# Moving three of the six raw/low weight buffers of a fused two-model kernel from the top of SBUF down beside the other three

## The chip, the cores and the metric

The kernel runs on one NeuronCore of one Trainium2 chip. The metric is the device time of one execution in microseconds (us), median of the runs. The engines are TensorE (PE; its weight loads are listed as PEld), VectorE (DVE), ScalarE (ACT), GpSimd (POOL) and SyncE (SP), which issues most transfers. SBUF has 128 partitions; an address below is a byte offset inside a partition.

## The reference, cut to what matters

Everything is float32; 256 tokens of width 1024 pass through eleven groups of matrix products.

```python
for i in range(2):                       # first model
    h = h + 0.5 * swiglu(rmsnorm(h), ffn1_w_in[i], ffn1_w_out[i])      # 1024 -> 2 x 2816 -> 1024
    h = h + (short_conv_mixer if i == 0 else dilated_attention_mixer)(rmsnorm(h))
    h = h + 0.5 * swiglu(rmsnorm(h), ffn2_w_in[i], ffn2_w_out[i])
# second model
h = h + gate_m * hybrid_mixer(xm)        # retention and gated delta rule, 1024 -> 8200 -> 1024
h = h + gate_f * hierarchical_moe(xf)    # 16 experts of width 512, two of one group per token
out = rmsnorm(h) * norm_out_w
```

## The kernel before, in words

**Units.** All large weights stream through SBUF in 320 units of 128 x 2048 float32 (8,192 bytes a partition). The stages and their first units (`U0`) are: ffn0 0, conv 33, conv_out 45, ffn1 49, ffn2 82, att 115, att_out 151, ffn3 155, mix 188, mix_out 220, moe 224. Unit `u` is brought by two transfers from SP into `raw[u % 6]` (`load_unit`, L363). ACT copies it, rounded to the type float32r, into `hi[u % 4]` (`round_unit`, L398). DVE writes the difference of the two into `lo[u % 6]` (`split_unit`, L404), which lies on the same bytes as `raw[u % 6]`. A product of two float32 matrices is then three products of float32r parts (`product`, L469 to L471): high by high, high by low and low by high.

```python
def unit_slot(i):
    with ExitStack() as sc:
        raw.append(sb(f"raw{i}", [P, UNIT], F32, sc))
    lo.append(sb(f"lo{i}", [P, UNIT], F32R))
def unit_parts(u):
    return hi[u % SPLIT][:, :], lo[u % RAW][:, :]
```

The number `u % 6` is called the unit's slot below. SP may load unit `u` once unit `u - 6` has been used by PE (semaphore `pair_used`).

**How PE uses a unit.** In a trace row `ps<-a,b`, `a` is the moving operand and `b` the stationary one, loaded ahead of it. `xT` holds the normalized, turned activations, high and low parts (16,384 bytes a partition).
- Gate/up units of the four feed-forward (FFN) stages (`gate_up`, L942 and L944): weights stationary, `xT` moving; 16 products of 512 columns with `hi` alternate with 16 of 256 columns with `lo`.
- Output units (`out_unit`): stationary parts of the hidden activations (`ffn_hhi`, `ffn_hlo`), moving `hi`, `lo`, `hi` in turn; 24 products of 512 columns. conv_out, att_out and mix_out do the same with other stationary tiles.
- `feat_unit` (conv and the first part of mix): weights stationary, `xT` moving, 48 products of 256 columns.
- `tok_unit` (attention): moving `hi` and `lo`, 24 products of 512 columns; the stationary operand is every second token of `xT`.
- `early_units` (the first two units of a stage): stationary `xT`, moving weights, 256 columns.
- mix (`chunk_half`) and the split experts of moe: stationary parts of activations side by side in SBUF, moving weights, 512 columns. Experts with few tokens are not split: PE reads `raw` itself (L3355, L3369).

In an FFN stage the order is: two early units, then for each of ten hidden steps two gate/up units, and an output unit after most steps; three units make one such step, so two steps use all six slots. All 320 units run in number order, and nothing in the program's order depends on where a buffer lies.

**The SBUF map.** Tensors are allocated in the order of the calls, bottom up. From the program's memory map, as byte offsets:

| tensor | before |
|---|---|
| hi0 to hi3 | 8,320 to 41,087 |
| raw/lo slots 0, 1, 2 | 41,088; 49,280; 57,472 |
| xT (moe: xT_plain) | 65,664 |
| w16 (moe: e_in, e_plain) | 82,048 |
| stage memory (FFN, conv, att, mix and moe tiles share it) | 98,432 to 193,023 |
| raw/lo slots 3, 4, 5 | 193,024; 201,216; 209,408 |
| h, ident and small tables | from 217,600 |

Of the kernel before, what the change touches and what calls it, by code (L numbers as in the profile page):

```python
# [46 lines left out]
RAW = 6  # L47
# [44 lines left out]
def build(nc, a, out):  # L92
    with ExitStack() as ctx:
# [46 lines left out]
        def sb(name, shape, dt=F32, scope=ctx):  # L140
            return scope.enter_context(nc.sbuf_tensor(name, shape, dt))
# [5 lines left out]
        def unit_slot(i):  # L147
            with ExitStack() as sc:
                raw.append(sb(f"raw{i}", [P, UNIT], F32, sc))
            lo.append(sb(f"lo{i}", [P, UNIT], F32R))  # L150

        for i in range(RAW // 2):
            unit_slot(i)
        with ExitStack() as sc:
            xT_plain = sb("xT_plain", [P, KT, 2, T], F32, sc)
# [179 lines left out]
            sb("below_gate_row", [P, GATE_ROW_AT // 4], F32, sc)  # L335
            gate_row = sb("gate_row", [P, 2, D], F32, sc)
        sb("stage_home", [P, STAGE // 4])
        for i in range(RAW // 2, RAW):
            unit_slot(i)
        h = sb("h", [P, TT, D])  # L340
        ident = sb("ident", [P, P])
        ones = sb("ones", [P, P])
# [3453 lines left out]
```

## Time and profile before

| what | value |
|---|---|
| time, median of 3 runs | 1770.33 us (1769.58 to 1771.99) |
| span of the profiled execution | 1768.5 us |
| PE busy | 1743.6 us, 99% of the span |
| DVE, ACT, POOL busy | 67%, 52%, 7% |
| transfers | 382.65 MB, mean 216 GB/s |

The span runs from the first to the last instruction of one profiled execution. For that execution the page gives its span and no other time; the median of the runs lies 1.8 us above this span. A busy PE is one whose pipeline holds some product; how fast the products follow each other is seen only from the length of a stretch with a known number of them.

### The profile page before, as it was taken

What the parts mean: (1) busy time and instruction counts of PE and PEld (TensorE: products, weight loads), DVE (VectorE), ACT (ScalarE), POOL (GpSimd) and SP (SyncE); (2) the same over time, 40 slices, a digit from 0 to 9 for tenths busy, and PEclk for the clock granted to TensorE, in tenths of its full rate; (3) what the DMA queues carried; (4) which work ended last, traced back from release to release, by engine and by line L of the source; (5) the groups of instructions that cost most, each with busy time, mean ns of one, the idle gap of its engine ahead of it and who ended that gap; (6) DMA issues with size and microseconds to landing.
All of it is one profiled execution on the core that took longest, in us unless ns stands there. A gap on an engine that the chain in (4) does not pass through costs nothing. (4 is left out here: it accounts for less than half of the span.)

```text
span 1768.5 us, 24969 instructions
## 1 busy us (share of the span) xinstructions
PE 1743.6 (99%) x10018; PEld 1441.8 (82%) x10018; DVE 1180.9 (67%) x1446; ACT 918.2 (52%) x1166; POOL 125.2 (7%) x129
## 2 busy tenths in 40 slices
PE   9999999999999999999999999999999999999997
PEld 8888999888888888888888888898888876655765
DVE  5876666777665556665685777689955682533768
ACT  5544544544465445454476544566445552433675
POOL 3000000000000000000040000010400012101210
PEclk9999999999999999999999999999999999999999
DMA  9987555878566655555563878554433558899896
GB/s 308 319 254 233 166 172 168 274 240 260 160 190 188 190 188 187 172 185 188 170 115 108 271 242 255 181 183 134 139 120 119 168 187 294 310 340 351 316 381 229
DMA packets 333714, 382.65 MB, mean 216 GB/s; under 512 B 17011, under 2 KB 242729, under 8 KB 333600
## 3 DMA queue, kind: packets, MB, share of 16 engines
q1 hardware_dynamic: 325732, 366.04, 63.6%
q0 software_dynamic: 7488, 14.86, 3.5%
q8 instruction: 79, 1.29, 0.3%
q14 instruction: 35, 0.29, 0.1%
q10 hardware_dynamic: 380, 0.18, 0.0%
HBM read 379.05 MB, written 10.62 MB: 220 GB/s over the span
## 5 line engine op out<-in xcount | busy, mean ns | idle before, releaser
L404 DVE TENSOR_TENSOR lo<-raw,hi 128x2048 fp32r<-128x2048 f32 x274 | 625.1, 2296 | 164.0 <-ACT hi L398 163.8
L398 ACT ACTIVATE hi<-raw 128x2048 fp32r<-128x2048 f32 x274 | 520.5, 1912 | 87.2 <-PE ps L471 56.8
L942 PE MATMUL ps<-xT,hi 128*128 128x512 f32 x1280 | 449.9, 395 | 0.0
L944 PE MATMUL ps<-xT,lo 128*128 128x256 f32 x1280 | 357.6, 279 | 0.0
L469 PE MATMUL ps<-hi,xT 128*128 128x512 f32 (+1 forms) x816 | 306.3, 375 | 3.5 <-DVE xT L678 1.5
L470 PE MATMUL ps<-lo,xT 128*128 128x512 f32 (+1 forms) x816 | 299.0, 366 | 0.0
L471 PE MATMUL ps<-hi,xT 128*128 128x512 f32 (+1 forms) x816 | 298.5, 366 | 0.0
L942 PEld LDWEIGHTS ps<-xT,hi 128*128 128x128 f32 x1280 | 240.1, 188 | 56.6
L944 PEld LDWEIGHTS ps<-xT,lo 128*128 128x128 f32 x1280 | 241.2, 188 | 1.3
L469 PEld LDWEIGHTS ps<-hi,xT 128*128 128x128 f32 x816 | 155.2, 190 | 33.5 <-issue 5.4
L471 PEld LDWEIGHTS ps<-hi,xT 128*128 128x128 f32 x816 | 155.2, 190 | 25.2
L470 PEld LDWEIGHTS ps<-lo,xT 128*128 128x128 f32 x816 | 155.4, 190 | 22.6
L808 ACT ACTIVATE ffn_sum<-ps 128x512 f32<-128x512 f32 x80 | 47.7, 596 | 222.2 <-PE ps L944 222.2
L469 PE MATMUL ps<-hi,ffn_hhi 128*128 128x512 f32 x352 | 139.8, 397 | 0.0
L471 PE MATMUL ps<-hi,ffn_hlo 128*128 128x512 f32 x352 | 137.8, 392 | 0.0
L470 PE MATMUL ps<-lo,ffn_hhi 128*128 128x512 f32 x352 | 137.7, 391 | 0.0
L882 DVE TENSOR_TENSOR ffn_sum<-ps,ffn_sum 128x512 f32<-128x512 f32 x80 | 55.1, 688 | 66.9 <-ACT ffn_sum L808 66.9
L471 PEld LDWEIGHTS ps<-hi,ffn_hlo 128*128 128x128 f32 x352 | 66.1, 188 | 14.9
L469 PEld LDWEIGHTS ps<-hi,ffn_hhi 128*128 128x128 f32 x352 | 66.1, 188 | 14.0
L470 PEld LDWEIGHTS ps<-lo,ffn_hhi 128*128 128x128 f32 x352 | 66.2, 188 | 12.3
L1263 POOL DMA_DIRECT2D bt<-bias_by_distance x16 | 12.2, 759 | 864.5 <-DVE amax L1494 864.5
L469 PE MATMUL ps<-xT,hi 128*128 128x256 f32 x256 | 72.7, 284 | 0.0
(504 smaller groups left out, 2304.5 us busy)
## 6 DMA issues: line engine op xcount, KB each, us to landing
raw<-in_ffn_w_in SPq DMA_DIRECT2D x174, 512.0 KB, 5.0
raw<-in_ffn_w_out SPq DMA_DIRECT2D x88, 512.0 KB, 4.3
raw<-in_attn_w_qkv SPq DMA_DIRECT2D x72, 512.0 KB, 4.2
raw<-in_w_in SPq DMA_DIRECT2D x64, 512.0 KB, 4.5
raw<-in_w_gate SPq DMA_DIRECT2D x64, 512.0 KB, 4.9
raw<-in_w_up SPq DMA_DIRECT2D x64, 512.0 KB, 6.2
raw<-in_w_down SPq DMA_DIRECT2D x64, 512.0 KB, 5.9
modraw<-in_mod_w SPq DMA_DIRECT2D x48, 512.0 KB, 6.6
```

Source lines behind the costliest of these rows:

```text
L398: nc.scalar.activation(hi[u % SPLIT][:, :], raw[u % RAW][:, :], ACT.Copy).then_inc(S("hi_ready"), 1)
L404: nc.vector.tensor_tensor(lo[u % RAW][:, :], raw[u % RAW][:, :], hi[u % SPLIT][:, :].bitcast(F32), ALU.subtract).then_inc(S("lo_ready"), 1)
L469: nc.tensor.matmul(dst, w_hi, x_hi, start=start, stop=False, skip_group_check=True)
L470: nc.tensor.matmul(dst, w_hi, x_lo, start=False, stop=False, skip_group_check=True)
L471: return nc.tensor.matmul(dst, w_lo, x_hi, start=False, stop=stop, skip_group_check=True)
L808: nc.scalar.activation(m["sum"][ft][:, :, :], ps[:, GU[ft][0]:GU[ft][1] + 1, T:2 * T], ACT.Copy).then_inc(S("gu_part"), 1)
L882: nc.vector.tensor_tensor(whole, ps[:, GU[ft][0]:GU[ft][1] + 1, 0:T], whole, ALU.add).then_inc(S("gu_sum"), 1)
L942: nc.tensor.matmul(ps[:, GU[ft][g], :], w_hi[:, k, g, :], xT[:, k, :, :], start=k == 0, stop=False, skip_group_check=True)
L944: last = nc.tensor.matmul(ps[:, GU[ft][g], 0:T], w_lo[:, k, g, :], xT_hi[:, k, :], start=False, stop=k == KT - 1, skip_group_check=True)
L1263: pool.dma_start(bt[hd % 4][:, 1:4, :], same).then_inc(S(f"bias_tile{hd % 4}"), 16)
```

## The change

All six slots are allocated at the bottom, and `xT` behind them. Slots 3, 4 and 5 move from the end of the stage memory to right behind slot 2.

```diff
-        for i in range(RAW // 2):
+        for i in range(RAW):
             unit_slot(i)
         with ExitStack() as sc:
             xT_plain = sb("xT_plain", [P, KT, 2, T], F32, sc)
...
         sb("stage_home", [P, STAGE // 4])
-        for i in range(RAW // 2, RAW):
-            unit_slot(i)
         h = sb("h", [P, TT, D])
```

By the same rule of allocation the map becomes: hi0 to hi3 as before; slots 0, 1, 2 as before; slots 3, 4, 5 at 65,664, 73,856 and 82,048; xT at 90,240; w16 at 106,624; stage memory at 123,008; h and what follows it at 217,600 as before. Slots 3 to 5 and the tensors from xT to the end of the stage memory change places; xT, w16 and the stage memory go up by 24,576 bytes. No instruction, wait, queue or size changes.

## Rows read from the trace of the kernel before

**Rows 1.** The page: busy time, share of the span and instructions by engine.

```profile
PE 1743.6 (99%) x10018; PEld 1441.8 (82%) x10018; DVE 1180.9 (67%) x1446; ACT 918.2 (52%) x1166; POOL 125.2 (7%) x129
```

**Rows 2.** Windows of conv, units 38 and 39: start:end, length, PE busy, clock, DMA, GB/s.

```profile
234.51:240.27 5.76, 5.76 (x50) 1.00 0.56 182
240.27:245.99 5.72, 5.72 (x50) 1.00 0.55 183
```

**Rows 3.** Windows of attention: units 129 and 134.

```profile
754.62:760.12 5.50, 5.50 (x25) 1.00 0.62 192
...
783.17:788.77 5.60, 5.60 (x25) 1.00 0.60 187
```

**Rows 4.** PE's timeline where unit 88 of ffn2 ends and unit 89 begins.

```profile
527.48 0.28 PE L944 MATMUL ps<-xT,lo 128*128 128x256 f32 x1
527.60 0.40 PE L469 MATMUL ps<-hi,ffn_hhi 128*128 128x512 f32 x1
```

**Rows 5.** Windows of two hidden steps of ffn2, units 87 to 92.

```profile
516.39:522.00 5.61, 5.61 (x33) 1.00 0.55 187
522.00:527.60 5.60, 5.60 (x34) 1.00 0.63 187
527.60:533.14 5.55, 5.55 (x26) 1.00 0.62 176
533.14:538.69 5.55, 5.55 (x33) 1.00 0.60 205
538.69:544.24 5.55, 5.55 (x34) 1.00 0.69 189
544.24:549.69 5.45, 5.45 (x26) 1.00 0.70 193
```

**Rows 6.** Windows of ffn0 (units 13, 14) and ffn3 (units 163, 164).

```profile
88.37:93.88 5.50, 5.50 (x26) 1.00 0.78 225
93.88:99.52 5.64, 5.64 (x33) 1.00 0.93 307
```

```profile
1006.17:1011.81 5.64, 5.64 (x33) 1.00 0.78 253
1011.81:1017.46 5.65, 5.65 (x34) 1.00 1.00 296
```

**Rows 7.** Windows of two hidden steps (six units): ffn0, ffn1, ffn2, ffn3.

```profile
93.88:127.42 33.54, 33.54 (x177) 1.00 0.85 260
377.27:410.57 33.30, 33.30 (x177) 1.00 0.82 253
516.39:549.69 33.30, 33.30 (x177) 1.00 0.63 189
1006.17:1039.67 33.49, 33.49 (x177) 1.00 0.82 251
```

**Rows 8.** Windows of the two early units: ffn1 (slots 1, 2), ffn2 (slots 4, 5).

```profile
297.65:310.03 12.37, 12.37 (x105) 1.00 0.47 137
487.15:499.29 12.14, 12.14 (x105) 1.00 0.46 138
```

**Rows 9.** Windows of conv_out unit 45 (slot 3) and att_out unit 152 (slot 2).

```profile
274.70:280.25 5.54, 5.54 (x26) 1.00 0.68 189
```

```profile
942.66:948.10 5.44, 5.44 (x25) 1.00 0.67 192
```

**Rows 10.** Windows of moe units 284 (slot 2) and 286 (slot 4), 12 products each.

```profile
1651.21:1653.94 2.73, 2.73 (x13) 1.00 1.00 338
...
1657.16:1659.97 2.80, 2.80 (x13) 1.00 0.98 357
```

**Rows 11.** Windows of the stages mix with mix_out, and moe: all engines.

```profile
1146.70:1415.90 269.20, 267.34 (x1861) 228.35 (x1861) 202.48 (x288) 148.05 (x207) 26.54 (x22) 1.00 0.45 146
1415.90:1768.50 352.60, 333.56 (x1563) 223.74 (x1561) 201.08 (x232) 174.20 (x201) 59.11 (x45) 0.98 0.84 301
```

**Rows 12.** Window of 15 us in moe: length, PE busy, clock, DMA, GB/s.

```profile
1625.00:1640.00 15.00, 11.80 (x46) 0.77 0.91 353
```

## The prediction

> **What bounds the kernel now.** I read the page's busy times first. PE holds work for 99% of the span, DVE for 67% and ACT for 52% [rows 1]. So the end is set by PE nearly everywhere, and what counts is how fast its products follow each other, which busy shares don't tell. For that I cut PE's timeline at the first product of each unit (the tile names change there, as from `xT,lo` to `hi,ffn_hhi` in [rows 4]) and read windows from one cut to the next. One window is then the PE time of one unit, with a known number of products; the clock in these rows is 1.00, so it explains no difference between them. The instruction count of a window takes in one or two products that overlap its edges.
>
> The reader is to compare units that do the same work from different slots. In conv, a unit in slot 2 takes 5.76 us and the next one, in slot 3, 5.72, at 182 and 183 GB/s of transfers [rows 2]. In attention slot 3 takes 5.50 and slot 2 takes 5.60 [rows 3]. In ffn2 the output unit takes 5.55 in slot 5 and 5.45 in slot 2, the gate/up units 5.61 and 5.60 in slots 3 and 4, 5.55 and 5.55 in slots 0 and 1 [rows 5]. I call slots 0 to 2 low and 3 to 5 high. The pattern repeats to 0.01 us through a stage, so it isn't chance, and slots within a class behave alike. High slots differ from low ones in two things: they lie more than 130 KB further up, and they begin at a multiple of 256 bytes, where `hi`, the low slots, `xT` and the stage memory begin 128 bytes past one. Which of the two matters I can't tell from this trace. The change removes both: all slots will lie together at the low slots' offset. So I price it by giving every high slot the pace of a low one.
>
> **The change part by part.** No instruction is added or removed, and no wait or queue is passed. ACT and DVE work on the same bytes for PE as before, and where PE is never idle there is slack beside it [rows 1].
>
> *FFN steps.* This is the largest part and the one where I had to choose, since low gate/up units show two paces: 5.55 us in ffn2 [rows 5], 5.64 and 5.65 in ffn0 and ffn3 [rows 6]. What differs is the unit ahead of them. The quick pace stands behind a high output unit (5.55, slot 5) in [rows 5] and carries over to the next unit. The slow one stands behind a low output unit: unit 14 follows unit 13 [rows 6], and in ffn3 unit 163 follows a low output unit in slot 0, and 164 keeps the pace. After the change the unit ahead is always low, so I take the slow pace: a step of 5.64 + 5.65 + 5.50 (the low output unit behind slow gate/up units, unit 13 in [rows 6]) = 16.79, two steps 33.58. Two steps now take 33.54, 33.30, 33.30 and 33.49 [rows 7]: the differences are 0.04 + 0.28 + 0.28 + 0.09 = 0.69 us. A stage has 20 gate/up and 9 output units, 29/6 = 4.8 times six: +3.3 us. With the quick pace two steps would take 2 x (5.55 + 5.55 + 5.45) = 33.10, the differences -0.44 - 0.20 - 0.20 - 0.39 = -1.23, times 4.8 = -5.9 us. These are the bounds.
>
> *Attention.* 36 units, 18 in high slots. Each goes from 5.50 to 5.60 [rows 3], those with transposes among them by as much: 18 x 0.10 = +1.8 us. Low units behind low units already take 5.60 here, so this has one answer.
>
> *256-column units.* Seven high feat units (four in conv, three in mix) at 0.04 [rows 2]: +0.3. The two early units take 12.37 us in low slots and 12.14 in high ones [rows 8]; conv and ffn2 have both in high slots, ffn3 and mix one each, which costs at most half: 0.23 x 2 + 0.15 = +0.6. Together +0.9.
>
> *512-column products with a stationary operand in one piece.* Here the low slots are the quicker ones: 5.44 against 5.54 for 24 products [rows 9], 2.73 against 2.80 for 12 [rows 10], that is 4 to 6 ns for each product. About 220 such products in high slots are in conv_out, att_out, mix_out and the last output units of the FFN stages: -0.9 us. mix has 24 units of 24, half of them high, 288 products: -1.2. In moe about half of some 880 products of split experts: -1.8. In mix and moe PE is idle for 1.9 us of 269 and 19 us of 353 [rows 11], waiting for DVE, ACT and transfers, and a quicker product ahead of such a wait is given back in it. I take two thirds of the 3.0, so this part is -0.9 - 2.0 = -2.9; the bounds are -0.9 (all of it given back) and -3.9.
>
> *The moved xT, w16 and stage memory* go up by 24,576 bytes, a multiple of 256, so their offset stays. That distance alone costs something has no row: the stationary operands of the output units (`ffn_hhi`, at 98,432) and of att_out (`xT`, at 65,664) give 5.45 and 5.44 with low weights [rows 5, 9], so 32 KB of distance makes no difference of more than 0.01. I take nothing. Bounds: the stage memory's pace could at worst change as that of a slot does, 0.10 a unit either way on 36 output units, 3.6 us.
>
> *Transfers and the unsplit experts.* Transfers move the same bytes at the same rate beside a low and a high unit [rows 2]; nothing is taken. PE reads `raw` directly in the unsplit experts, eight products a unit; no row sets a low one beside a high one alone. The nearest, 0.07 us for 12 products [rows 10], would make 0.05 a unit and 1.0 us for some 21 high units, either way; nothing is taken.
>
> *Sum.* +3.3 + 1.8 + 0.9 - 2.9 = +3.1 us. On the profiled span 1768.5 becomes 1771.6; the median of the runs stands 1.8 us above the span, so 1773.4 us. That is 0.18% more. A difference under 0.2% (3.5 us) can't be told from no change with this kernel, so the sum lies just inside that bound.
>
> The Trainium skill would have this edit cost nothing: "TensorE: Matmul & The Clock Gate", in "Step-by-step: what each phase is for", gives PE two independent SBUF read ports, so that loading the next weights takes no bandwidth from the running product, and "SBUF — State Buffer", in "Who interferes with whom", says that PE and ACT never wait on anyone. By that rule the time would stay at 1770.3. The trace doesn't agree: the same 48 products take 5.76 and 5.72 us by slot alone [rows 2]. The rule stays as the third rival.
>
> **The rivals.**
> *Quick gate/up units.* If the FFN stages settle at 5.55 a gate/up unit, the FFN part is -5.9: -5.9 + 1.8 + 0.9 - 2.9 = -6.1, 1764.2 us, faster. For it: ffn1 and ffn2 show that low units can keep this pace from one unit to the next [rows 5]. Against it: there it always starts behind a high slot, and none is left. It decides if the first gate/up units behind a low output unit are quick.
> *Given back in mix and moe.* The forecast's other terms hold, but DVE's splits and the transfers set the end there, and none of the 3.0 us arrives: +3.3 + 1.8 + 0.9 - 0.9 = +5.1, 1775.4 us, slower. For it: the transfer engines are 84% busy over moe [rows 11]. Against it: PE is busy for 95% of that stage. It decides once less than about 1.6 of the 3.0 arrives, where the sum passes 3.5 us.
> *No effect of place.* What separates the units could be something else that runs with the slot number, and the change would do nothing: 1770.3 us. Against it: the stages begin in different slots, and the classes still go by slot.
> *The low clock in moe.* PE waits near 1630 us and then runs with a mean clock of 0.77 in that window [rows 12]. At half its clock (1.2 against 2.4 GHz) for some 7 of the 15 us it loses about 3.4. If the later start removes that, the forecast ends at 1770.0, no change to be told; if a second such dip comes, it is the slower rival's time by another way.
>
> **How the numbers follow.** Forecast 0.58 (1771.4 to 1775.0: the 512-column products at their low bound, less 1.0 for the unsplit experts, up to where the given-back case begins; 0.34 of it within 0.2% and 0.24 above); quick gate/up units 0.20; given back 0.10; no effect of place 0.07; no dip 0.05. Faster 0.20, same 0.34 + 0.07 + 0.05 = 0.46, slower 0.24 + 0.10 = 0.34. The range reaches from just below the quick case, 1763.8, to just above the given-back one, 1775.8.
>
> **What would show it.** In the profile after: attention units without transposes all 5.60; conv feat units all 5.76; early pairs 12.37; output units of conv_out and att_out all 5.44; gate/up units 5.64 and 5.65 in every slot of all four FFN stages, two steps 33.58. The prediction is wrong if former high slots keep their pace at the new place, if gate/up units show 5.55 in most steps, or if low slots, whose bytes haven't moved, change pace because `xT` did: then the distance to `xT` matters and each term needs another row.

## The result, and the profile after

The changed kernel takes 1777.27 us (median of 7 runs, 1774.79 to 1782.84) against 1770.33 (7 runs, 1768.28 to 1775.17). The ratio is 1.004, interval 1.003 to 1.005: 5 to 9 us slower. The forecast was 1773.4, and the time lies above the range that went with it. The two profiled executions span 1768.5 and 1775.5 us, which is the same 7.0.

The page after, its first line, answers to [rows 1]: PE still holds work for 98% of the span.

```profile
PE 1748.3 (98%) x10018; PEld 1445.4 (81%) x10018; DVE 1179.8 (66%) x1446; ACT 918.7 (52%) x1166; POOL 128.1 (7%) x129
```

Windows of PE after the change (start:end, length, PE busy, clock, transfer share, GB/s): conv units 38 and 39; attention units 129 and 134; ffn2 units 87 to 89; two steps of ffn0 and of ffn2; the early pairs of ffn1 and ffn2; conv_out 45; att_out 152; moe 284 and 286. They answer to [rows 2, 3, 5, 7, 8, 9, 10]. The transfer share counts a packet's whole time in the window in which it starts, so it can pass 1.

```profile
237.30:243.06 5.76, 5.76 (x50) 1.00 0.58 182
243.06:248.82 5.76, 5.76 (x50) 1.00 0.56 182
...
760.35:765.95 5.60, 5.60 (x25) 1.00 0.57 189
789.23:794.83 5.60, 5.60 (x25) 1.00 0.59 187
...
520.44:526.08 5.64, 5.64 (x33) 1.00 0.56 186
526.08:531.73 5.65, 5.65 (x34) 1.00 0.66 186
531.73:537.23 5.50, 5.50 (x26) 1.00 0.66 191
...
96.15:129.73 33.59, 33.59 (x177) 1.00 0.84 253
...
520.44:554.03 33.59, 33.59 (x177) 1.00 0.64 188
...
300.30:312.67 12.37, 12.37 (x105) 1.00 0.48 138
490.88:503.25 12.37, 12.37 (x105) 1.00 0.47 137
...
277.62:283.09 5.47, 5.47 (x26) 1.00 0.70 192
...
949.58:955.02 5.44, 5.44 (x25) 1.00 0.70 192
...
1657.94:1660.67 2.73, 2.73 (x13) 1.00 1.05 381
1663.85:1666.57 2.72, 2.72 (x13) 1.00 1.02 378
```

Every former high slot has taken the pace of a low one, as priced: 5.72 became 5.76 in conv, 5.50 became 5.60 in attention, two FFN steps take 33.59 in each FFN stage, the early pair of ffn2 went from 12.14 to 12.37, and the 512-column units from 5.54 to 5.47 and from 2.80 to 2.72. (The 5.47 is conv_out's first unit, behind a conv unit; its next one takes the 5.44 that was forecast.) So the paces of the matmuls aren't where the forecast missed. Cutting both traces at the first product of each stage (the last stage runs to the span's end) shows where it did:

| stage | before, us | after, us | difference |
|---|---|---|---|
| ffn0 | 203.26 | 205.76 | +2.50 |
| conv, conv_out | 93.37 | 93.51 | +0.14 |
| ffn1 | 189.50 | 190.58 | +1.08 |
| ffn2 | 185.55 | 186.95 | +1.40 |
| att, att_out | 287.28 | 288.97 | +1.69 |
| ffn3 | 186.68 | 187.08 | +0.40 |
| mix, mix_out | 269.25 | 268.21 | -1.04 |
| moe to the end | 352.58 | 353.41 | +0.83 |

ffn0 and moe stand out. In ffn0 most of the loss (2.15 of 2.50 us) is in three units. Windows of units 5, 6 and 7, first before, then after:

```profile
43.74:49.34 5.60, 5.60 (x33) 1.00 0.95 293
49.34:54.88 5.55, 5.55 (x34) 1.00 0.90 258
54.88:60.34 5.45, 5.45 (x26) 1.00 1.03 346
```

```profile
43.79:50.89 7.09, 5.80 (x33) 1.00 1.08 349
50.89:57.02 6.13, 5.92 (x32) 1.00 1.04 277
57.02:62.55 5.53, 5.53 (x24) 1.00 1.00 334
```

Unit 5 should take 5.64 and unit 6 5.65; they take 1.45 and 0.48 more, and PE is idle in both. The timeline after, around 50 us, read backwards from PE (start, length, instruction, idle time ahead of it and what ended it):

```profile
50.89 0.50 PE L940 MATMUL ps<-xT,hi 128*128 128x512 f32 x1 [1.29 <-DVE ffn_sum L880]
...
47.94 2.29 DVE L402 TENSOR_TENSOR lo<-raw,hi 128x2048 fp32r<-128x2048 f32 x1 [8.93 <-ACT hi L396]
50.15 0.68 DVE L880 TENSOR_TENSOR ffn_sum<-ps,ffn_sum 128x512 f32<-128x512 f32 x1
...
45.99 1.92 ACT L396 ACTIVATE hi<-raw 128x2048 fp32r<-128x2048 f32 x1 [9.42 <-DMA raw<-in_ffn_w_in]
```

PE waits for DVE's `ffn_sum`, which stands in DVE's queue behind the split of unit 6; the split waits for ACT's rounding of unit 6, and that for unit 6's bytes, which landed at 45.97 us. The same steps before the change:

```profile
42.03 1.92 ACT L398 ACTIVATE hi<-raw 128x2048 fp32r<-128x2048 f32 x1 [6.35 <-DMA raw<-in_ffn_w_in]
...
43.98 2.30 DVE L404 TENSOR_TENSOR lo<-raw,hi 128x2048 fp32r<-128x2048 f32 x1 [5.86 <-ACT hi L398]
46.19 0.68 DVE L882 TENSOR_TENSOR ffn_sum<-ps,ffn_sum 128x512 f32<-128x512 f32 x1
```

There `ffn_sum` ended at 46.87, 2.5 us before PE came to its next unit at 49.34. The chain is now 3.96 us later, so the cover is used up. The lateness begins with the first transfers into slots 3 to 5: unit 3 lands at 22.17 us instead of 21.39, unit 5 at 34.15 instead of 28.15. The queues' view from 13 to 23 us gives GB/s in 40 slices of 0.25 us, when SP's queue holds nothing but weights; first before, then after:

```profile
GB/s 287 291 289 285 293 293 293 289 289 287 291 295 287 293 291 287 291 289 289 320 342 346 348 344 346 348 344 348 350 442 367 412 428 393 426 377 393 459 410 385
DMA packets 5003, 3.36 MB, mean 336 GB/s; under 512 B 99, under 2 KB 4770, under 8 KB 5002
```

```profile
GB/s 289 287 299 291 291 291 287 287 289 293 295 291 291 281 295 291 289 293 291 289 285 293 293 291 289 293 289 283 295 287 295 332 328 375 383 328 393 426 377 426
DMA packets 4904, 3.09 MB, mean 309 GB/s; under 512 B 95, under 2 KB 4732, under 8 KB 4903
```

Before, the rate steps from about 290 to 346 GB/s at 17.9 us, and goes on at still other rates when the larger packets of an output unit follow. The step is where the transfers into slots 1 and 2 end (18.58 us) and those into slot 3 begin. After the change slot 3 is filled at 290 as well. Transfers into a high slot were quicker all along, and the change took that away. That stood in the trace of before, in a stretch that the prediction didn't use.

The stages of [rows 11] after, mix with mix_out and moe (length, then busy time of PE, PEld, DVE, ACT, POOL, then clock, transfer share, GB/s):

```profile
1153.88:1422.09 268.21, 266.31 (x1862) 228.50 (x1862) 202.37 (x288) 148.15 (x207) 26.64 (x22) 1.00 0.45 146
1422.09:1775.50 353.41, 333.81 (x1563) 225.57 (x1561) 200.26 (x232) 174.55 (x201) 61.83 (x45) 0.98 0.84 300
```

Whether moe's +0.83 belongs to the change can't be said from one pair of executions; the experiments give more of them.

### The profile page after: what moved, and what is told of

The parts are those of the page before. It is cut to its first block and busy times, and to the rows that moved or that the text cites. A ratio compares the mean times of both kernels' runs of the same rounds, so it can differ in the third digit from the quotient of the medians.

```text
span 1775.5 us, 24969 instructions
## 1 busy us (share of the span) xinstructions
PE 1748.3 (98%) x10018; PEld 1445.4 (81%) x10018; DVE 1179.8 (66%) x1446; ACT 918.7 (52%) x1166; POOL 128.1 (7%) x129
```

## The experiments

Two theories to begin with. *Offset*: what counts is where a buffer starts within 512 bytes, for PE's pace and for the transfers. *Distance*: what counts is how far the slots lie from the other operands. All maps below keep every instruction; only unused bytes are put between buffers, taken from the end of the stage memory. (The cuts leave out the line that makes the stage memory smaller by as much.) In short form, as starts modulo 512 of high buffers / slots / xT, the kernel before is 128 / 128 in slots 0 to 2, 0 in slots 3 to 5 / 128, and after the change all are 128.

| kernel | high / slots / xT | packet, ns | conv | attention | two FFN steps | time, us | ratio (interval) |
|---|---|---|---|---|---|---|---|
| before | 128 / 128, 0 / 128 | 31.4 | 5.76, 5.72 | 5.60, 5.50 | 33.30 | 1770 to 1772 | |
| after | 128 / 128 / 128 | 33.2 | 5.76 | 5.60 | 33.59 | 1777.27 | 1.004 (1.003 to 1.005) |
| after, again | 128 / 128 / 128 | 32.9 | 5.76 | 5.60 | 33.59 | 1777.69 | 1.0036 (1.0023 to 1.0049) |
| all at 512 | 0 / 0 / 0 | 27.2 | 5.76 | 5.60 | 33.59 | 1773.64 | 1.0011 (1.0001 to 1.002) |
| all at 256 | 256 / 256 / 256 | 27.3 | 5.76 | 5.60 | 33.59 | 1773.2 | 1.0009 (1.0 to 1.0019) |
| all at 64 past 256 | 320 / 320 / 320 | 32.6 | 5.76 | 5.60 | 33.59 | 1779.73 | 1.006 (1.0045 to 1.0076) |
| old place, high slots off | 128 / 128 / 128 | 33.2 | 5.76 | 5.60 | 33.59 | 1775.96 | 1.0031 (1.002 to 1.0042) |
| new place, old offsets | 128 / 128, 0 / 128 | 31.4 | 5.76, 5.72 | 5.60, 5.50 | 33.30 | 1770.9 | 0.9991 (0.9981 to 1.0002) |
| slots at 512 | 128 / 0 / 128 | 27.3 | 5.71 | 5.50, 5.49 | 33.49 | 1772.66 | 1.001 (0.9999 to 1.002) |
| three offsets | 128 / 0 / 256 | 27.5 | 5.68 | 5.58 | 33.71 | 1778.99 | 1.0037 (1.0023 to 1.0052) |
| xT at 128 | 0 / 0 / 128 | 27.3 | 5.69 | 5.55 | 33.32 | 1770.67 | 0.9998 (0.9989 to 1.0006) |
| xT at 128, again | 0 / 0 / 128 | 27.1 | 5.69 | 5.56 | 33.32 | 1769.84 | 1.0001 (0.999 to 1.0011) |
| xT at 64 | 0 / 0 / 64 | 27.2 | 5.65 | 5.52, 5.60 | 33.28 | 1768.79 | 0.9992 (0.9983 to 1.0001) |

"Packet" is the mean time of a 512-byte packet in the first 24 us, from the trace's packet records. The units are conv's 38 and 39, attention's 134 and 129, and two FFN steps in ffn2; where two figures stand, the first is the unit in slot 2 and the second the one in slot 3. The kernel before was timed anew beside each group, with medians of 1770.31 to 1771.54.

**Everything at 512.** The map after, moved up by 384 bytes.

```diff
+        sb("pad_below_hi", [P, 96])
         hi = [sb(f"hi{i}", [P, UNIT], F32R) for i in range(SPLIT)]
```

> The changed map with 384 bytes of padding below hi, so that hi, all six slots, xT, w16 and the stage memory begin at multiples of 512 bytes (in the changed kernel all begin 128 bytes past one). Theory, offset: PE's pace depends on the offsets of its two operands against each other, which are all equal as in the changed kernel (feat units 5.76, attention 5.60, gate/up 5.64 and 5.65 us), and a transfer of 512 KB in 512-byte packets is quick where the slot begins at a multiple of 512 (about 1.4 us when the queue is full, against 1.75). So the wait in unit 5 of ffn0 is gone and moe is shorter: 1771 to 1774 us. Rival, distance: slots are quick to fill when they lie far from hi and xT; then 1777 us and 1.75 us a transfer. Rival, chance: what the change cost beyond PE's pace is scatter between executions; then about 1774, but with transfers still at 1.75 us.

The paces are those of after to 0.01 us, packets are quick, and unit 5 takes 5.64 again. With the same pace and quicker transfers ffn0 takes 203.72 us against 205.76. The time is in the offset theory's range; the quick packets speak against both rivals. (At 346 and 290 GB/s 512 KB take 1.5 and 1.8 us, a little more than the 1.4 and 1.75 of the expectation.)

**Old place, high slots off.** The map before, with slots 3 to 5 at the top 384 bytes lower.

```diff
             unit_slot(i)
+        sb("pad_below_h", [P, 96])
         h = sb("h", [P, TT, D])
```

> The map of before with slots 3 to 5 still at the top, but 384 bytes lower, so that they begin 128 bytes past a multiple of 512 like everything else. Offset theory: PE paces as after the change in all slots (feat 5.76, attention 5.60, output units 5.44 to 5.50), transfers at about 1.75 us into all slots, and the time of the changed kernel, 1775 to 1778.5 us, though no buffer has moved by more than 384 bytes. Rival, distance: 1770 us and the two paces of before by slot.

Conv units 38, 39 and attention units 129, 134 of it:

```profile
236.14:241.90 5.76, 5.76 (x50) 1.00 0.55 182
241.90:247.66 5.76, 5.76 (x50) 1.00 0.57 182
...
759.19:764.79 5.60, 5.60 (x25) 1.00 0.60 189
788.07:793.67 5.60, 5.60 (x25) 1.00 0.57 187
```

No slot has changed place in the map, and the paces are those of the change, with slow packets and a late unit 5 (6.31 us). The time is in the offset theory's range.

**New place, old offsets.** The map after, with slots 3 to 5 at multiples of 512.

```diff
         for i in range(RAW):
+            if i == RAW // 2:
+                sb("pad_mid", [P, 96])
             unit_slot(i)
+        sb("pad_below_xT", [P, 32])
```

> The changed map, with padding so that slots 3 to 5, now beside the others, begin at multiples of 512 as they did at the top; hi, slots 0 to 2, xT, w16 and the stage memory stay 128 bytes past one. Offset theory: everything as in the kernel before, by slot: feat 5.72 and attention 5.50 us in slots 3 to 5, transfers about 1.4 us into them, 1769 to 1772 us. Rival, distance: as the changed kernel, 1777 us.

The same four units:

```profile
234.65:240.41 5.76, 5.76 (x50) 1.00 0.57 182
240.41:246.13 5.72, 5.72 (x50) 1.00 0.58 183
...
754.76:760.26 5.50, 5.50 (x25) 1.00 0.58 192
783.31:788.90 5.60, 5.60 (x25) 1.00 0.57 187
```

These are the rows of before [rows 2, 3], from slots that lie together at the bottom. The seven stages ahead of moe take what they took before to 0.14 us, although xT, w16 and the stage memory have moved up as in the change. With the run above this settles it: the offset sets the pace, and distance does nothing.

**xT at 128 past 512.** As everything at 512, with 128 bytes below xT and 384 above it.

```diff
+        sb("pad_below_xT", [P, 32])
...
         xT = sb("xT", [P, KT, 2, T], F32R)
+        sb("pad_above_xT", [P, 96])
```

> As the run with everything at multiples of 512, but xT alone begins 128 bytes past one. Offset theory: transfers as quick as there. Attention falls to 5.50 in all 36 units (-3.6 us), feat units to 5.72 or less (15 units, -0.6), early pairs to 12.14 (six, -1.4); products with xT as the stationary operand in one piece rise by 4 ns (mix 576, moe about 300: +3.6); output units stay at 5.45 to 5.50; gate/up units come to between 5.55 and 5.65 (80 units, -8 to 0). In sum 2 to 10 us under the run with everything at 512: 1763 to 1771 us. If only the slots against hi count and not xT, no change against that run.

Conv 5.69, attention 5.55: shifting `xT` against both kinds of weights helps, as shifting the slots does. Attention stays short of the 5.50 that was expected, and the early pairs come to 12.33 us, not 12.14. att_out's unit 152 goes the other way, from 5.44 to 5.575, and mix takes 247.5 us against 245.6, so little is left.

**Slots at 512 alone.**

```diff
         hi = [sb(f"hi{i}", [P, UNIT], F32R) for i in range(SPLIT)]
...
+        sb("pad_above_hi", [P, 96])
         for i in range(RAW):
             unit_slot(i)
+        sb("pad_below_xT", [P, 32])
```

> The map after the change, with 384 unused bytes between the high buffers and the slots: all six slots start at a multiple of 512 bytes, and the high buffers, xT and the rest at 128 past one, so every slot stands to them as slots 3 to 5 did before the change. By the offset theory all six then go at the pace of the old high slots (conv feature units 5.72 us in every slot, attention 5.50), 512-byte packets take about 27 ns in the crowded first 24 us, and the whole gains about what the change lost in matmul pace: some 4 us, 1766 to 1769. By the rival that the distance between a slot and the high buffers sets the pace, the units stay at 5.76 and 5.60 and only the transfers gain: 1772 to 1775.

The time missed the offset theory's figure and fell into the rival's; the units didn't. Two of attention (129, 134) and two FFN steps of ffn2:

```profile
755.81:761.30 5.49, 5.49 (x25) 1.00 0.62 195
784.17:789.66 5.50, 5.50 (x25) 1.00 0.58 191
...
517.19:550.68 33.49, 33.49 (x177) 1.00 0.61 188
```

Conv and attention gain in every slot. What I had extrapolated wrongly is the FFN: two steps take 33.49 where slots of both kinds alternate in 33.30 [rows 7], a loss of 0.6 us in ffn1 and 0.9 in ffn2. I had also left out the 512-column products that go slower in such slots: mix with mix_out takes 270.48 us against 269.25, and att_out's unit 152 takes 5.60 against 5.44.

**Everything at 256.** As everything at 512, with 128 bytes below `hi` instead of 384.

```diff
+        sb("pad_below_hi", [P, 32])
```

> The map after the change moved up by 128 bytes as a whole: high buffers, slots, xT and the stages' memory all start at 256 past a multiple of 512 bytes. Their offsets against each other are those of the map after the change, so the matmul pace stays (5.76, 5.60, and 5.64, 5.65, 5.50). If a 512-byte packet goes quickly only where it starts at a multiple of 512, packets take about 33 ns at the start and unit 5 of the first stage waits as after the change: 1775 to 1779. If a multiple of 256 is enough, they take about 27 ns, as with everything at 512: 1772 to 1775.

Units 5 to 7 of ffn0, with the queues from 13 to 23 us, and the rounding of unit 6 with the sum behind its split:

```profile
43.66:49.30 5.64, 5.64 (x33) 1.00 0.95 275
49.30:54.95 5.65, 5.65 (x34) 1.00 0.87 265
54.95:60.45 5.50, 5.50 (x26) 1.00 1.02 337
```

```profile
DMA packets 5093, 3.48 MB, mean 348 GB/s; under 512 B 100, under 2 KB 4839, under 8 KB 5092
```

```profile
37.70 1.92 ACT L397 ACTIVATE hi<-raw 128x2048 fp32r<-128x2048 f32 x1 [2.06 <-DMA raw<-in_ffn_w_in]
...
41.86 0.68 DVE L881 TENSOR_TENSOR ffn_sum<-ps,ffn_sum 128x512 f32<-128x512 f32 x1
```

348 GB/s against 309; unit 6 is rounded 8.3 us earlier than after the change, and the wait is gone. A multiple of 256 is enough. This is the cleanest single comparison: the matmul paces of the change without its slow packets.

**Three offsets.** As slots at 512 alone, with 256 bytes below `xT` instead of 128, and 384 above it.

```diff
-        sb("pad_below_xT", [P, 32])
+        sb("pad_below_xT", [P, 64])
...
+        sb("pad_above_xT", [P, 96])
```

> As the kernel with the slots alone at multiples of 512 bytes, but with xT at 256 past one: high buffers, slots and xT then have three different offsets. If the matmul pace depends on whether two of the three share an offset, this is the quickest map so far: conv feature units at or below 5.69 us and attention at or below 5.50, in all 1763 to 1768. If only the offset between high buffers and slots counts, it is as with xT at 128: 1766 to 1769.

It came 11 us above the range. Only conv gained (5.68); attention went back to 5.58, and two FFN steps take 33.71, the most of all maps. The idea that the pace rises as fewer operands share an offset falls with it.

**After, again.** No edit.

> The kernel after the change once more, beside the same runs of the kernel before as the other maps of this call. The first timing gave 1.004 of before; 1775 to 1779 is expected by every theory. In the trace the first stage's unit 5 waits again (about 7.1 us against 5.6), and the experts' stage shows whether its length in the first trace (0.8 us over before) was this change or the low clock of one execution: by the transfers theory it is again 1 to 2 us longer than matmul pace makes it, by the clock rival it varies by more than that from run to run.

Unit 5 took 7.66 us this time, ffn0 206.66, moe 352.76. So moe is 0.2 us above before, not 0.8, and the wait is back, with an ffn0 that is 0.9 us longer.

**Everything at 64 past 256.** As everything at 512, with 192 bytes below `hi`.

```diff
+        sb("pad_below_hi", [P, 48])
```

> The map after the change moved up by 192 bytes as a whole: high buffers, slots, xT and the stages' memory start at 64 past a multiple of 256 bytes. Offsets against each other are those of the map after the change, so the matmul pace stays (5.76, 5.60, and 5.64, 5.65, 5.50). If every start that is off a multiple of 256 costs a 512-byte packet the same, packets take about 33 ns in the crowded first 24 us, unit 5 of the first stage waits, and the time is that of the change: 1775 to 1779. If a multiple of 64 is as good as one of 256, they take about 27 ns, and the time is 1772 to 1775.

Slow packets (32.6 ns; 309 GB/s from 13 to 23 us), and unit 5 takes 7.28 us. The time is a little above the expected range. It is the median of four executions only: the three slower ones have a mean granted clock of 0.992 to 0.994, and the traced one, at 0.996, took 1776.22 us.

**xT at 64 past 512.** As xT at 128, with 64 bytes below it and 448 above.

```diff
-        sb("pad_below_xT", [P, 32])
+        sb("pad_below_xT", [P, 16])
```

> The map with everything at a multiple of 512 bytes but xT, which here starts 64 past one instead of 128. Packets stay at about 27 ns. If any offset between xT and the weights helps the matmuls, the units are as with xT at 128: conv feature units 5.69 us, attention 5.55, gate and up 5.60 and 5.62, and the time is 1768 to 1772. If it has to be 128, they are as with no offset, 5.76, 5.60, 5.64 and 5.65: 1772 to 1775.

Conv unit 38, attention units 129 and 134, two FFN steps of ffn2:

```profile
232.78:238.43 5.65, 5.65 (x50) 1.00 0.57 186
...
751.42:757.02 5.60, 5.60 (x25) 1.00 0.55 189
780.23:785.75 5.52, 5.52 (x25) 1.00 0.59 190
...
513.17:546.45 33.28, 33.28 (x177) 1.00 0.62 190
```

The two attention figures don't go by slot here, for all six slots start at 0; why they differ isn't known. The quickest map of all, but 0.9992 with an interval up to 1.0001 isn't told from no change.

**xT at 128, again.** No further edit.

> The map with everything at a multiple of 512 bytes and xT at 128 past one, once more, as the one that came nearest to beating the kernel before (0.9998, interval 0.9989 to 1.0006; its profiled span was 2.1 us shorter). Forecast from the units of its first trace, without the experts' stage: 0.2 us under before. So 1769 to 1772, within 0.2% of before; if the short span of its profile is what it is worth, 1767 to 1770.

1.0001: the shorter span in its first trace was one execution. No map here beats the kernel before beyond doubt.

## Why the prediction missed

*FFN, +3.3.* Came true, with the slow pace that I chose. In the kernel with everything at 256, where no wait disturbs ffn0, the four stages take +0.40, +1.09, +1.42 and +0.40 us: +3.3. (These hold their early pairs and last output units too, which are priced in other terms.)

*Attention, +1.8.* The stage took +1.79.

*256-column units, +0.9.* conv took +0.41 where four units and its early pair make 0.39; the others don't stand alone in a stage.

*512-column products, -2.9.* conv_out took -0.27, att_out -0.10, mix with mix_out -1.04 against about -0.8 (two thirds of 1.2, two high units of mix_out at 0.1, less 0.2 for the dearer 256-column units in mix): a little more arrived than I took. moe stays within its scatter: the two traces at the pace of before (before; new place, old offsets) have 352.58 and 355.23 us, the six with one offset for all 353.41, 354.81, 351.00, 351.27, 352.76 and 352.26. Their means differ by -1.3, near the -1.2 that I had taken, but single traces differ by 3.8. So the +0.83 of the first pair is no sign of a loss, and -1.2 isn't shown.

*The moved xT and stage memory, 0.* With the old offsets at the new place every stage ahead of moe keeps its time to 0.14 us. Distance costs nothing.

*Transfers.* This is the step that failed: "Transfers move the same bytes at the same rate beside a low and a high unit [rows 2]; nothing is taken." Those rows have 182 and 183 GB/s at transfer shares of 0.56 and 0.55. Those queues were half idle and show what PE asked for, not what a transfer can do; and as SP loads several units ahead, the transfers in a unit's window aren't those into its own slot. Where the queue is full, at the start, a slot off a multiple of 256 takes 290 GB/s and one on it 346. I had also counted on slack beside a PE that is never idle; in ffn0 the slack of the chain behind a transfer was 2.5 us, and the transfers came 3.96 us later. That made the wait: 2.1 us of ffn0's +2.50 (205.76 against 203.66 with everything at 256), 3.0 in the second trace of the same kernel. I had no term for it in the sum, no bound for it in the range, and no sign for it in the list of what would show me wrong. That the slow packets make the wait is shown: in the four traces whose slots are all off a multiple of 256 unit 5 takes 6.31 to 7.66 us, in the nine other traces 5.55 to 5.64.

*The sum.* Of the 7.0 us between the two profiled spans, 4.1 are the pace outside moe (1419.01 us in the kernel at 256, 1414.90 before), 2.1 are this wait, and 0.8 is moe. The forecast had 4.3, nothing and -1.2 in their place, so its miss of 3.9 us on these spans is 2.1 of wait and 2.0 of moe, less 0.2. Moe's part isn't shown to last. What decides is the change with quick packets: its two maps (everything at 512, at 256) take 1773.64 and 1773.2 us, inside the range, 2.0 and 1.6 above before by their ratios (1.0011 and 1.0009), where the forecast had 3.1.

The four timings with slow packets lie 5.5 to 10.6 us above before (1.0031, 1.0036, 1.004, 1.006). That puts some 4 to 9 us on the transfers, where the traces place 1.0 to 3.0 in ffn0. In part this is within the intervals, which are 2 to 3 us to either side, and the largest figure comes from four executions only, three of them at a low mean clock; but all four are more than the traces place. Unit 5 varies from 6.31 to 7.66 us among the four traces, so it may be longer in other executions, and ahead of moe no other stage shows a difference. Where the rest of it is lost is left open.

*The rivals.* Quick gate/up units: no step shows 5.55. Given back in mix and moe: its 1775.4 us came nearest, but mix kept its gain. No effect of place: the slot's address does decide, since 384 bytes less for the high slots alone bring 1.0031 (old place, high slots off); only the distance has no effect. The Trainium skill's rule that stood beside it, two independent read ports ("TensorE: Matmul & The Clock Gate", "Step-by-step: what each phase is for"), doesn't agree with 5.76, 5.71, 5.69 and 5.65 us for the same unit at four sets of offsets.

The low clock in moe didn't go. Windows at half the granted clock while PE still had work in moe, first before, then after:

```profile
1633.23:1640.06 6.83, 5.99 (x16) 0.50 0.76 291
```

```profile
1430.16:1433.58 3.42, 3.42 (x14) 0.50 0.55 199
1460.88:1464.30 3.42, 3.42 (x10) 0.50 0.66 246
1641.79:1645.20 3.41, 3.23 (x8) 0.50 1.05 391
```

That is 6.8 us before and 10.2 after. At half pace 3.4 us more cost at most 1.7, an estimate, which could be most of moe's 2.0. But the clock alone doesn't order the traces: after, again, has one such stretch of 3.4 us and a moe of 352.76. So this isn't shown either.

On transfers the Trainium skill has a rule that I should have weighed: "DMA: Bandwidth & Descriptors", "How a descriptor splits into AXI transactions", lets a transaction start only at a 256-byte boundary, so that a descriptor that starts off one costs an extra transaction. The page puts this in terms of the bytes that a transaction reads; I carry it over to the writes into a slot. By its beats, an estimate from that page, 512 bytes take 16 at a boundary, 20 at 128 past (1.25 times) and 18 at 64 past (1.13). The traces agree on the boundary (27.3 ns at 256, 27.2 at 512) and on 128 (33.2 / 27.2 = 1.22), but not on 64 (32.6 / 27.2 = 1.20); there the measurement decides.

## What to carry to other kernels

Before a buffer is moved, write down its start modulo 512 bytes before and after: a move by itself cost nothing here, and three slots starting 128 bytes past a multiple of 512 cost 0.3 to 0.4%. Read a transfer's rate only from a stretch where its queue is full; the half-idle ones here showed demand. And ask of a transfer that seems hidden how much later it may land: here it was 2.5 us, in one place, and with quick packets, which kept the wait away, the time was in the forecast's range.

## What the runs showed of the hardware

- A stream of matmuls whose operands all start at one offset runs at one pace whatever that offset is (0, 128, 256 or 320 modulo 512): 5.76, 5.60 and 33.59 us agree to 0.01 in six kernels. Different offsets change it by up to 3%, in both directions: conv units 5.65 to 5.76, attention 5.49 to 5.60, att_out's unit 152 5.44 to 5.60, two FFN steps 33.28 to 33.71. Which operands meet, and why three offsets slow the FFN, isn't known.
- Slots of two kinds in turn can be quicker than either kind alone: two FFN steps of ffn2 take 33.30 mixed, 33.59 with all slots at 128, and 33.49 with all at 0.
- 512-byte packets into a buffer at a multiple of 256 bytes take 27 ns in the full queue of the first 24 us, and 33 into one that starts 64 or 128 past it. At 2,048 bytes, in moe, no such cost is seen: 93.4 ns after, 93.2 with everything at 512.
